# A decoder layer on eight cores: both residual projections and the last two norms turned feature-major

**Profiler page.** How to read it: one execution, slowest core, us unless ns; L and a number is a source line. 1 busy time by engine, 2 the same in 40 slices (tenths; PEclk the granted TensorE clock), 3 DMA queues, 4 the chain that set the end, 5 groups by cost and what they waited for, 6 DMA issues and landing times.

```text
span 778.2 us, 12582 instructions; the slowest of 8 cores (772.4 to 778.2 us)
## 1 busy us (share of the span) xinstructions
PE 728.5 (94%) x4411; PEld 383.1 (49%) x4434; DVE 343.2 (44%) x526; ACT 264.2 (34%) x553; POOL 87.8 (11%) x148
## 2 busy tenths in 40 slices
PE   1679999998699999999999999999999999999997
PEld 0445655554345555555555555555555444444444
DVE  4999879897258882122121221212212122333233
ACT  6689697551354451111111111111111121111112
POOL 2032265431000010010010010010000000000000
PEclk9999999999899999999999999999999999999999
DMA  8926485558758854243233233233220233333321
GB/s 255 285 66 133 97 181 83 101 94 161 182 218 269 257 176 87 41 68 55 42 64 60 41 58 64 42 53 70 41 41 0 109 108 109 109 109 108 109 84 79
DMA packets 41517, 83.82 MB, mean 108 GB/s; under 512 B 3952, under 2 KB 20336, under 8 KB 41456
## 3 DMA queue, kind: packets, MB, share of 16 engines
q1 hardware_dynamic: 30656, 58.49, 24.0%
q0 software_dynamic: 10368, 24.12, 19.4%
q10 hardware_dynamic: 432, 0.41, 0.2%
HBM read 84.10 MB, written 23.02 MB: 138 GB/s over the span
## 4 chain that ended last, share of the span: by engine, by line
PE 87%; DVE 5%; issue 3%; ACT 2%; DMA 2%; POOL 0%; DVEq 0%; ACTq 0%; SPq 0%; POOLq 0%
PE PSUM L470 42%; PE PSUM L484 19%; PE PSUM L312 11%; PE PSUM L455 8%; PE PSUM L292 2%; PE PSUM L444 1%; PE PSUM L618 1%; ACT CT L693 1%; DMA z_s<-UG 1%; DVE TB L1060 1%; DVE XN L1026 1%; DMA PART<-parb 1%; PE PSUM L413 1%; PE PSUM L355 1%; PE PSUM L407 1%
## 5 line engine op out<-in xcount | busy, mean ns | idle before, releaser
L470 PE MATMUL PSUM<-XT,WGU 128*128 128x436 bf16 (+1 forms) x1760 | 324.0, 347 | 0.0
L470 PEld LDWEIGHTS PSUM<-XT,WGU 128*128 128x128 bf16 x1760 | 171.9, 98 | 151.0
L1162 DVE TENSOR_TENSOR ACT<-PSUM,SIL 128x436 bf16<-128x436 f32 (+1 forms) x110 | 67.2, 611 | 252.6 <-PE PSUM L470 252.3
L484 PE MATMUL PSUM<-WD,ACT 128*128 128x512 bf16 x689 | 151.2, 379 | 2.0 <-DVE ACT L1162 1.3
L949 ACT ACTIVATE SIL<-PSUM 128x436 f32<-128x436 f32 (+1 forms) x110 | 58.6, 533 | 259.0 <-PE PSUM L470 258.9
L312 PE MATMUL PSUM<-XT,WIN 128*128 128x436 bf16 (+1 forms) x640 | 125.6, 353 | 2.7 <-DVE VX L1085 2.5
L484 PEld LDWEIGHTS PSUM<-WD,ACT 128*128 128x128 bf16 x704 | 68.8, 98 | 84.3 <-issue 1.4
L312 PEld LDWEIGHTS PSUM<-XT,WIN 128*128 128x128 bf16 x640 | 61.3, 99 | 57.3 <-issue 7.0
L455 PE MATMUL PSUM<-WOUT,MIX 128*128 128x512 bf16 x264 | 60.8, 381 | 0.5
L624 ACT ACTIVATE JNK<-X1R 128x1024 bf16<-128x1024 f32 x16 | 16.9, 1057 | 130.2 <-DVE X1R L1403 130.2
L1403 DVE TENSOR_TENSOR X1R<-PSUM,X1R 128x512 f32<-128x512 f32 x32 | 22.1, 691 | 79.5 <-PE PSUM L484 79.5
(11 more groups left out here) (164 smaller groups left out, 506.0 us busy)
## 6 DMA issues: line engine op xcount, KB each, us to landing
WGU<-wgu POOLq DMA_DIRECT2D x22, 512.0 KB, 5.2
XR<-x SPq DMA_DIRECT2D x17, 512.0 KB, 13.0
X<-x SPq DMA_DIRECT2D x17, 512.0 KB, 6.6
x_s<-X SPq DMA_DIRECT2D x17, 512.0 KB, 3.9
X1R<-x_s SPq DMA_DIRECT2D x17, 512.0 KB, 4.2
y<-YO SPq DMA_DIRECT2D x16, 512.0 KB, 2.9
WD<-wd POOLq DMA_DIRECT2D x22, 256.0 KB, 5.9
WIN<-win POOLq DMA_DIRECT2D x16, 256.0 KB, 6.1
```

Of the source, the lines that this page charges most:

```text
L470: mm = e.matmul(PSUM[:, b, 0:hi - lo], lhsT=WGU[f % 3][:, gi, k, :], rhs=XT[:, k, lo:hi], start=(k == 0), stop=(k == 7))
L484: mm = e.matmul(PSUM[:, b, :], lhsT=ACT_[f][:, t * 128:(t + 1) * 128], rhs=WD[f][:, half * 512:(half + 1) * 512], start=(f == 0), stop=(f ...
L1162: e.tensor_tensor(out=ACT_[f][:, lo:hi], in0=PSUM[:, b, 0:hi - lo], in1=SIL[(5 * f + q) % 2][:, 0:hi - lo], op=MUL).then_inc(ACV.sem, ACV. ...
```

**Starting point.**

| what | value |
|---|---|
| time, median of 3 runs | 778.86 us (777.93 to 778.92) |
| the profiled execution: span of its slowest core | 778.2 us (cores 772.4 to 778.2) |
| TensorE busy over the span | 728.5 us, 94% |
| VectorE, ScalarE, GpSimd busy | 343.2, 264.2, 87.8 us |
| 268 to 340 us (end of the output projection, start of gate and up): TensorE busy | 71.89 of 72.00 us |
| 400 to 590 us (gate and up): TensorE busy | 190.00 of 190.00 us |
| 590 to 778 us (end of gate and up, down projection, end): TensorE busy | 180.70 of 188.00 us |
| gate and up (L470), 1760 matmuls of 436 columns (and of 432) | 324.0 us |
| granted TensorE clock from 268 us on | 1.00 |

**Computes.**

```python
def rms_norm(x, g):
    y = x * lax.rsqrt(jnp.mean(x * x, axis=-1, keepdims=True) + EPS)
    return y * g

xn = rms_norm(x, norm_mix)                    # first norm
conv_out, ssm_out = ...                       # from xn @ w_in: short convolution, S5 state space group
x = x + concat(conv_out, ssm_out) @ w_out     # output projection, 1024 -> 1024
hn = rms_norm(x, norm_ffn)                    # second norm
x = x + (silu(hn @ w_gate) * (hn @ w_up)) @ w_down   # 1024 -> 2816 -> 1024
y = rms_norm(x, norm_final)                   # third norm
```

**Modification.** Both projections take the weight block as the stationary operand and 436 positions as the moving one (the down projection cuts the last chunk into 304 and 128), so that their results lie feature-major, like the other tensors; x, the spilled residual and y lie in memory in the same layout. The sum over features for the norms now runs over partitions. For the second norm ScalarE squares each block, GpSimd adds the eight blocks, and TensorE multiplies the sum by a matrix of ones, 32 output rows wide, one quarter of the chunk into each quarter of the partitions. ScalarE and VectorE take the root and its reciprocal on that, and TensorE spreads it to all 128 partitions (`roots`) with matrices that select one row. For the third norm VectorE adds the squares, except in the last chunk of 128, where TensorE does. All these sums and spreads are matmuls in 32-bit floats. The transposes of the second norm are gone.

```diff
+DCH = CH5[:4] + [(CH5[4][0], 2048), (2048, NPOS)]
@@ tensor
-            def w_out(t):
-                e.wait_ge(*GTV((last_q(t), 3)))
-                for half in range(2):
...
-                    for k in range(8):
-                        mm = e.matmul(PSUM[:, b, :], lhsT=MIX[k][:, t * 128:(t + 1) * 128],
-                                      rhs=WOUT[k][:, half * 512:(half + 1) * 512], start=(k == 0), stop=(k == 7))
+            def w_out(q, dm):
+                lo, hi = CH5[q]
...
+                b = next(wix)
...
+                for k in range(8):
+                    mm = e.matmul(PSUM[:, b, 0:hi - lo], lhsT=WOUT[k][:, dm * 128:(dm + 1) * 128],
+                                  rhs=MIX[k][:, lo:hi], start=(k == 0), stop=(k == 7))
+            def sums(ci, q, dm, src, ready, first, last):
+                nb = sel_n(ci, q) // 4
+                e.wait_ge(*ready)
...
+                for j in range(4):
+                    mm = e.matmul(PSUM[32 * j:32 * j + 32, 6, 0:nb], lhsT=ONE[:, :], rhs=src[:, j * nb:(j + 1) * nb],
+                                  start=first, stop=last, tile_position=(0, 32 * j), skip_group_check=True)
+            def sums1(q):
+                sums(1, q, 7, SUM[q % 2], SUP((q, 7)), True, True)
+            def sums2(d, dm):
+                sums(2, d, dm, TQ[dm % 5], SQ((2, d, dm)), dm == 0, dm == 7)
+            def roots(ci, q, b, sig_, by):
+                nb = sel_n(ci, q) // 4
+                e.wait_ge(*RCP((ci, q)))
...
+                for j in range(4):
+                    mm = e.matmul(PSUM[:, b, j * nb:(j + 1) * nb], lhsT=SEL[:, j, :], rhs=RSN[q % 2][:, 0:nb],
+                                  start=True, stop=True)
...
-                    for f in range(NF):
-                        mm = e.matmul(PSUM[:, b, :], lhsT=ACT_[f][:, t * 128:(t + 1) * 128],
-                                      rhs=WD[f][:, half * 512:(half + 1) * 512], start=(f == 0), stop=(f == NF - 1))
+                for f in range(NF):
+                    mm = e.matmul(PSUM[:, b, 0:hi - lo], lhsT=WD[f][:, dm * 128:(dm + 1) * 128],
+                                  rhs=ACT_[f][:, lo:hi], start=(f == 0), stop=(f == NF - 1))
@@ tensor, the order
-            for t in range(NTILE):
-                w_out(t)
-                if t >= 3:
-                    tr(1, t - 3)
-            tr(1, 14)
-            gate_up(0, 0)
-            tr(1, 15)
-            gate_up(0, 1)
-            tr(1, 16)
...
+            for q in range(5):
+                for dm in range(8):
+                    w_out(q, dm)
+                    if q and dm == 2:
+                        sums1(q - 1)
+                    if q and dm == 4:
+                        roots(1, q - 1, 7, XNV, (1, q - 1, 7))
+            gate_up(0, 0, 0, wix)
+            gate_up(0, 0, 1, wix)
+            sums1(4)
+            gate_up(0, 1, 0, wix)
+            gate_up(0, 1, 1, wix)
+            roots(1, 4, 7, XNV, (1, 4, 7))
...
+            for d in range(5):
+                for dm in range(8):
+                    down(d, dm)
+                    if d and dm == 0:
+                        sums(2, d - 1, 0, ACC, AQV((d - 1, 7)), True, True)
+                    if d and dm == 1:
+                        roots(2, d - 1, 7, YOV, (d - 1, 7))
+            for dm in range(8):
+                down(5, dm)
+                if dm == 0:
+                    sums(2, 4, 0, ACC, AQV((4, 7)), True, True)
+                if dm == 2:
+                    roots(2, 4, 7, YOV, (4, 7))
+                if dm == 3:
+                    sums2(5, 0)
+                    sums2(5, 1)
+                if dm > 3:
+                    sums2(5, dm - 2)
+            sums2(5, 6)
+            sums2(5, 7)
+            roots(2, 5, next(wix), YOV, (5, 1))
@@ gpsimd
+            def add_squares(q, dm):
...
+                e.tensor_tensor(out=SUM[q % 2][:, 0:n], in0=SQT[(m - 1) % 4][:, 0:n] if dm == 1 else SUM[q % 2][:, 0:n],
+                                in1=SQT[m % 4][:, 0:n], op=ADD).then_inc(SUP.sem, SUP.up((q, dm)))
@@ vector
+            def add1(q, dm):
...
+                e.tensor_tensor(out=x2k(q, dm), in0=PSUM[:, b, 0:n], in1=x2k(q, dm), op=ADD).then_inc(
+                    X1V.sem, X1V.up((q, dm)))
+            def norm1(q, k):
+                lo, hi = CH5[q]
+                e.wait_ge(*RB((1, q)))
+                e.scalar_tensor_tensor(out=XT[:, k, lo:hi], in0=x2k(q, k), scalar=PARA[:, A_G2 + k:A_G2 + k + 1],
+                                       in1=PSUM[:, BK.of["rb", 1, q], 0:hi - lo], op0=MUL, op1=MUL).then_inc(
+                    XNV.sem, XNV.up((1, q, k)))
...
+            inverse(2, 5)
+            e.wait_ge(*RB((2, 5)))
+            e.wait_ge(*YGP(7))
+            rb = PSUM[:, BK.of["rb", 2, 5], 0:128].unsqueeze(1).to_broadcast([128, 4, 128])
+            for h in range(2):
+                e.tensor_tensor(out=YT[:, 4 * h:4 * h + 4, :], in0=YT[:, 4 * h:4 * h + 4, :], in1=rb, op=MUL).then_inc(
+                    YOV.sem, YOV.up((5, h)))
@@ sync
-            for t in range(NTILE):
-                e.wait_ge(*X1V((t, 1)))
-                e.dma_start(out=x1_s[t * 128:(t + 1) * 128, :], in_=X2[t % 8][:, :]).then_inc(
...
+            for q in range(5):
+                store_x1(q, 0)
+                store_x1(q, 1)
+                if q == 2:
+                    e.wait_ge(*STX[0](1))
+                    e.wait_ge(*XNV((1, 0, 7)))
+                    load_x2(4)
```

More of the change, by code:

```diff
@@ L37 @@
 A_BG, A_CW, A_EPS, A_HPI, A_IOTA = 0, 4, 16, 17, 18
-NPA = A_IOTA + NCP
+A_G2 = A_IOTA + NCP
+A_G3 = A_G2 + 8
+NPA = A_G3 + 8
 CH5 = [(lo, min(lo + 436, NPOS)) for lo in range(0, NPOS, 436)]
@@ L273, in program @@
         xt_sig = lambda ci, t, hh: XTV if hh == 1 and (ci == 1 or t % 2) else XTA
-        last_q = lambda t: min(q for q in range(5) if CH5[q][1] >= (t + 1) * 128)
+        part = lambda d, lo, hi: d[:, 8 * lo:8 * hi]
+        kn = lambda t, n: t[:, 0:8 * n].rearrange("p (k n) -> p k n", k=8)
+        x2k = lambda q, k: kn(X2T[q % 4], CH5[q][1] - CH5[q][0])[:, k, :]
+        chunk = lambda d: min(d, 4)
+        x1k = lambda d, k: kn(X1R[chunk(d) % 3], CH5[chunk(d)][1] - CH5[chunk(d)][0])[
+            :, k, DCH[d][0] - CH5[chunk(d)][0]:DCH[d][1] - CH5[chunk(d)][0]]
+        sel_n = lambda ci, q: (CH5, DCH)[ci - 1][q][1] - (CH5, DCH)[ci - 1][q][0]
+        gu_order = [(0, 0), (0, 1), (0, 2), (0, 3), (1, 0), (0, 4)] + [(1, q) for q in range(1, 5)] + [
+            (f, q) for f in range(2, NF) for q in range(5)]
         need_t = lambda q: (CH5[q][1] + 127) // 128
@@ new lines, in sums @@
+            def sums(ci, q, dm, src, ready, first, last):
+                nb = sel_n(ci, q) // 4
+                e.wait_ge(*ready)
+                if first:
+                    for w in BK.turn(6, ("sm", ci, q), RT, (ci, q)):
+                        e.wait_ge(*w)
+                for j in range(4):
+                    mm = e.matmul(PSUM[32 * j:32 * j + 32, 6, 0:nb], lhsT=ONE[:, :], rhs=src[:, j * nb:(j + 1) * nb],
+                                  start=first, stop=last, tile_position=(0, 32 * j), skip_group_check=True)
+                mm.then_inc(SM.sem, SM.up((ci, q, dm)))
@@ L463, in gate_up, with down @@
                 if f == 0:
[L464 to L475, removed]
+                    e.wait_ge(*XNV((1, q, 7)))
+                b = next(ring)
+                for w in BK.turn(b, ("gu", f, q, gi), (SLA, ACV)[gi], (f, q)):
+                    e.wait_ge(*w)
+                for k in range(8):
+                    mm = e.matmul(PSUM[:, b, 0:hi - lo], lhsT=WGU[f % 3][:, gi, k, :], rhs=XT[:, k, lo:hi],
+                                  start=(k == 0), stop=(k == 7))
+                mm.then_inc(GU.sem, GU.up((f, q, gi)))
+            def down(d, dm):
+                lo, hi = DCH[d]
+                if (d, dm) == (0, 0):
                     e.wait_ge(*LDWD(NF - 1))
-                if t == 0:
                     e.wait_ge(*ACV((NF - 1, 4)))
[L479 to L482, removed]
-                    for f in range(NF):
-                        mm = e.matmul(PSUM[:, b, :], lhsT=ACT_[f][:, t * 128:(t + 1) * 128],
-                                      rhs=WD[f][:, half * 512:(half + 1) * 512], start=(f == 0), stop=(f == NF - 1))
-                    mm.then_inc(DN.sem, DN.up((t, half)))
+                b = next(wix)
+                for w in BK.turn(b, ("dn", d, dm), Y1V, (d, dm)):
+                    e.wait_ge(*w)
+                for f in range(NF):
+                    mm = e.matmul(PSUM[:, b, 0:hi - lo], lhsT=WD[f][:, dm * 128:(dm + 1) * 128],
+                                  rhs=ACT_[f][:, lo:hi], start=(f == 0), stop=(f == NF - 1))
+                mm.then_inc(DN.sem, DN.up((d, dm)))
             tr(0, 0)
@@ L612, in tensor @@
[L612 to L620, removed]
+            e.wait_ge(*LDWO(7))
@@ new lines, in tensor @@
+            for f, q in gu_order[2:]:
+                for gi in range(2):
+                    gate_up(f, q, gi, wix if f < 2 else eight)
```

(224 more changed lines are left out.)

251 lines of the change are left out of this document (82 added, 169 removed).

**Predicted.** The prediction took TensorE to bound the kernel where the change acts; its terms, -7.7 + 0.8 + 2.6 + 7.3 + 1.5 + 0.5 = +5.0 us, gave 783.9 us, range 778.5 to 790.0 us.

**Effect.** Slower: a run takes 2.1% more time than it did.

| | before | after |
|---|---|---|
| time, median | 778.89 us (777.93 to 779.28, 4 runs) | 794.98 us (794.39 to 795.3, 4 runs) |
| span of the profiled execution's slowest core | 778.2 us | 793.4 us |
| ratio after to before, 95% interval | | 1.0206 (1.0191 to 1.0221) |

A forecast was written before the change was run, and what follows sets the result against it.

The forecast's parts named there:

- TensorE bounds, other engines cost only where TensorE waits: Where the change acts, only TensorE's work, its waits and the chain behind its last matmul count; no size given.
- The transposes, 7.7 us: Output projection: the second norm's transposes go, 0.45 us for one tile's eight, seventeen tiles, -7.7 us.
- The widths of the projections' matmuls, 0.8 us: Output and down projections: narrower chunks, with a last one of 128 columns, cost about 0.8 us more.
- The spreads, 7.3 us: 32-bit matmuls spreading reciprocal roots to 128 rows: 0.18 us each, eleven groups of four, about +7.3 us.
- The sums, 2.6 us: 32-bit matmuls summing over partitions, 32 output rows wide: 53 ns each, 18 groups of four, about +2.6 us.
- The waits, 0.5 us: TensorE's in-order waits for the sums, first for GpSimd's adds behind the last chunk: may add 0.5 us.
- The end, 1.5 us: Behind the last matmul: two matmul groups in between and two halves of 512 multiplied serially on VectorE, about +1.5 us.
- The way to the other side: Spreads at 45 ns each, 2.0 us in all, end unchanged: -2.3 us, 776.6 us; faster by over 0.2% given 0.14.

**Why the prediction had the direction right and the size wrong.**

The main cause: the change put a new kind of work on the one engine that is never idle, and it costs more than the transposes that it removes. On TensorE's chain the 32-bit matmuls that sum over partitions and spread the reciprocal roots cost 15.6 us and its waits for their operands or for a PSUM bank 6.2 us, against 7.7 us of transposes. With the sums, roots and spreads of the second norm and of the third norm's first five chunks left out, the kernel took 775.64 us, 3 us less than the 778.5 us of the kernel before; with them it took 794.98 us. With both kinds of matmul in 16 bits and the second norm's spreads on two PSUM banks, the norms whole but less precise, it took 781.0 us. So some 13.5 of the 16 us go with the number format of these small matmuls and a wait for one PSUM bank.

Three terms of the forecast sum failed, all too small: the waits by 5.7 us, the spreads by 3.7 us and the sums by 2.0 us. Together that is 11.4 us, and the forecast of 783.9 us was 11.1 us short.

| step of the prediction | forecast, us | measured in the profile, us |
|---|---|---|
| transposes of the second norm gone | -7.7 | -7.7 (17 times 0.45) |
| other widths of the projections' matmuls | +0.8 | +1.5 |
| sums over partitions, 18 groups | +2.6 | +4.6 |
| spreads of the reciprocal roots, 11 groups | +7.3 | +11.0 |
| TensorE's in-order waits (forecast for operands; measured for operands and a bank) | +0.5 | +6.2 |
| end, behind the last matmul of the down projection | +1.5 | +2.1, of which 1.4 is the last sum and spread, counted above |

With 0.7 us of the end and the 1.85 us by which the untouched first stretch was shorter, these add to 14.5 us of the 15.2 us between the spans; the rest is small gaps.

- **TensorE bounds, other engines cost only where TensorE waits.** Right as far as the runs show: the time came back where TensorE's chain lost matmuls or waits. The third norm never had a transpose on TensorE, so all of its sums and spreads are pure addition there. Left out in the first five chunks, with the roots between them, they gave back 6.3 us.
- **The transposes, 7.7 us.** Right. Eight of them took 0.45 us on the chain, and the output projection without any sums or spreads took 58.8 us, against 65.4 us before with 15 tiles of transposes in it (15 times 0.45 is 6.75).
- **The widths of the projections' matmuls, 0.8 us.** Nearly, at 1.5 us. The output projection kept its time to 0.2 us (58.8 us against 65.4 less 6.75 us). With the sums and spreads of the first five chunks left out, the down projection's matmuls took 162.8 us (968 in 157.46 us and four groups of 1.33 us), against 161.5 us before; a group of 22 of 128 columns takes 1.33 us, 60 ns a matmul, where 128 columns at the projections' 0.422 ns would take 54.
- **The spreads, 7.3 us.** Mis-sized: 11.0 us. The forecast took the time per moving column from a form 32 output rows wide and multiplied by four. The trace shows that the columns do not set it: a group of four takes 0.87 to 1.01 us in the stream with 109 columns and 0.90 us with 76, and 1.06 us with 32 at the end. The likely reason is the loading of weights, which no run changes by itself: a load of 128 columns in 32 bits takes 192 ns and comes twice for each matmul, and the eight loads of the group at 777.3 us fill 0.97 us of its 1.07 us. In 16 bits a load takes 96 ns and comes once, and a group takes 0.19 to 0.26 us; with the spreads alone in 16 bits the kernel took 787.9 us, 7 us less. The Trainium skill, "TensorE: Matmul & The Clock Gate", section "Weight-path perf modes — Fast Weight Load (FWL) and DoubleRow", says that the fast way of loading weights is on when the number of weights is 128 and their type is not FP32. This trace is in line with it, 192 ns against 96 ns.
- **The sums, 2.6 us.** Mis-sized: 4.6 us. Four matmuls of 109 columns take 0.33 us, where the forecast's rate of 53 ns for 128 columns gives 0.18 us. That rate came from a run of 64 equal matmuls in 3.4 us (two records each), in which a cost of each group on its own does not show. Here such a cost does show: with 32 columns one group takes 0.20 us, and two in a row 0.26 us. In 16 bits the group of 109 columns took 0.16 us.
- **The waits, 0.5 us.** This step failed, and by the most: 6.2 us. It looked first at GpSimd's adds behind the last chunk of the second norm; TensorE did not wait for them in the kernel after, and for 0.3 us only once all the small matmuls were in 16 bits and the bank was doubled. The main wait was for a PSUM bank: all spreads of the second norm write bank 7, VectorE reads the spread of the chunk before out of it until it has scaled the last block, and that scaling stands in VectorE's order behind the add for the very group of matmuls that TensorE has just done. So TensorE had to stop for an add and a scaling, 1.4 us, three times. With two banks the three waits were gone and the kernel took 790.9 us, 4.1 us less by the ratio. Two more waits of some 1 us each, for the reciprocal of the second norm's last chunk and for the third norm's adds, come from chains over ScalarE and VectorE that are longer than the work TensorE has in between.
- **The end, 1.5 us.** Nearly right: 2.1 us, with a last spread of 1.06 us.
- **The way to the other side.** The case for a faster kernel supposed that the spreads, too, run at 45 ns a matmul and that the end gets no longer, and put the sum at -2.3 us. Its terms add to -1.8 us, so to 777.1 us and not 776.6; -2.3 us also drops the 0.5 us of waits. In 16 bits the spreads do run at about 50 ns, yet the kernel took 787.9 us: the sums and the waits alone, 4.6 and 6.2 us, outweigh the transposes.

**What to carry to other kernels.**

Where one engine is busy without a gap, write down each instruction that a change adds to it, with the cost of the whole group as it will stand in the stream; a per-column rate from a long run of another form was too low here for small groups. For the spreads the number format counted and the width did not: 0.87 to 0.19 us by going to 16 bits, no gain from 76 columns in place of 109. And for each operand that an in-order engine waits for, look also at the buffer that the engine writes: who reads it last, and what that reader itself waits for.

**What the runs showed of the hardware.**

- A 32-bit matmul with 128 columns of weights takes 0.22 to 0.25 us in a stream (0.87 to 1.01 us for four), with 109 or with 76 moving columns alike; the same with 109 columns in 16 bits takes 0.05 to 0.07 us (0.19 to 0.26 us for four).
- The three 1.4 us waits left the granted clock of TensorE untouched: it was 1.00 in the output projection, in gate and up and in the down projection after the change. With the third norm's sums and spreads left out, a stop of 2.4 us at the end came ahead of a fall: TensorE was busy for 0.54 of 3.6 us, the granted clock was 0.50 (the 1.2 GHz level) while the last spread ran, and that took 1.90 us in place of 1.06 us. With those of the second norm left out too, the same stop went with a granted clock of 0.72 and a last spread of 1.34 us.
- An add of two 436-column blocks in 32 bits takes GpSimd 1.11 us, while VectorE's add of such a block to one out of PSUM takes 0.61 us. The Trainium skill, "GPSIMD Engine Reference", section "3.1 Elementwise — side-by-side cycle accounting", gives an add of 2,048 elements in 32 bits as 1.96 times slower on GpSimd than on VectorE. Here it is 1.8 times, with 436 elements and against an add that reads PSUM.
- Leaving out five of six uses of a function lengthened the end: with only the last root left of the third norm, ScalarE loaded the table for the last root when it was needed, 1.28 us on the chain. In the kernel after, the same load of 1.28 us stands at the first root of the third norm (652.74 us), off the chain.
